# First feed-forward matrix of group 0 beside the attention of group 1, and earlier norms, in a two-layer hybrid encoder on 8 cores

## The chip, the cores and the metric

The kernel runs on the 8 cores of one Trainium2 chip, four to a die. Each core runs the same program on its own tokens and exchanges nothing. The time is that of the slowest core, in device microseconds (us); a comparison rests on several timed runs of each kernel, and the profile is of one more execution. Each core has TensorE (matmul), VectorE, ScalarE, GpSimd, a queue of DMAs that SyncE issues and one that GpSimd issues. Each engine works through its own instructions in order.

## The reference, cut to what matters

```python
def trunk(x, ...):                      # 2 layers
    for i in range(DEPTH):
        n = rms_norm(h, g_mix[i])
        if i == 0: y = attention_mixer(n, ...)   # qkv, q/k norm, window 128, w_o
        else:      y = gmlp_mixer(n, ...)        # u, v = gelu(n @ w_uv), spatial gating
        h = h + y
        n = rms_norm(h, g_ffn[i])
        h = h + square(relu(n @ ffn_w1[i])) @ ffn_w2[i]      # 1024 -> 4096 -> 1024
        gate = sigmoid(rms_norm(h, g_ple[i]) @ ple_w_gate[i])
        h = h + gate * (p[i] @ ple_w_proj[i])
```

A core has 2048 prompt tokens and 128 sample tokens (which attend to a cache). Model width is 1024, 16 query heads and 4 key heads of 64; a query tile of 128 tokens reads its own tile and the one before it.

## The kernel before, in words

The tokens run in two stages of 1024; a stage has group 0 and group 1 of 512 tokens (4 tiles of 128 each), and stage 1 also group 2, the 128 sample tokens. Activations lie transposed, with the 1024 features in 8 chunks of 128 partitions, so nearly all matmuls are 128x128 weights by 512 columns. One table, `ORDER`, lists every step of both stages, and all engines walk that one list and do what the step asks of them. `stage_order` (line 331) writes it. Steps named below: `sq`/`psq` a square of a norm on ScalarE or GpSimd, `nm` its sum over partitions by a matmul with ones (lines 933 and 961), `rs` the root (ScalarE), `ap` the norm applied by VectorE (line 1410); `kp`, `qp`, `vp` key, query and value projections (lines 997 and 1012), `hb` the norm of a head (line 1004 and after); `sc` one half of the scores of a tile and key head (lines 1024 and 1032, exponentials by ScalarE, line 1334), `pv` probabilities by values (line 1046, divided by VectorE, line 1455), `tr` the transposition of a finished tile (line 1088, copied by VectorE, line 1461); `ss` and `spv` the same for the samples; `wo` the output projection (line 1102, added to `h` on line 1475), `cp` the copy of `h` that the feed-forward part reads (line 1275); `w1` and `w2` the two feed-forward matrices (lines 1112 and 1122, `w1` through ScalarE on line 1341 and squared by VectorE on line 1488).

`merged` interleaves lists of steps by costs, in TensorE columns, so that they end together. In the attention part this mixes the attention of group 0 (tiles 0 to 3) with the projections of group 1, and the attention of group 1 (tiles 4 to 7) with the `wo` of group 0. Then comes the `wo` of group 1 (in stage 1 with the sample attention, and then that of group 2), and then `w1` for each of the 32 row blocks f, all groups in turn, `w2`, the gate and the second layer.

TensorE writes to 8 banks `pb0` to `pb7`. `tabulate` gives each step its bank; a bank is used again when ScalarE or VectorE has read it. Weights come in blocks of 1 MB through 6 slots, loaded by GpSimd's queue in a fixed rotation: a block is requested when the step that last reads the block 6 places before it is reached.

## Time and profile before

| | us |
|---|---|
| median of 3 runs | 2036.96 (2034.53 to 2198.08) |
| the profiled execution, time | 2037.76 |
| its span, slowest core | 2036.7 |
| spans of the 8 cores | 2027.8 to 2036.7 |
| TensorE busy | 1937.8 (95%) |
| VectorE, ScalarE, GpSimd busy | 866.9, 759.6, 296.9 |

All times of rows are from the span's start on the slowest core. On TensorE a matmul's row is longer than the distance to the next start, since matmuls are pipelined. Stage 0 begins its attention part at 0 and the first `w1` starts at 179.67 us; in stage 1 the attention part runs from 964.4 to 1141.6 us.

### The profile page before, as it was taken

Reading aid. Unit: us, or ns where it says so; the run is one execution under the profiler, and the core shown is the slowest. Engines: PE = TensorE matmul, PEld = TensorE weight load, DVE = VectorE, ACT = ScalarE, POOL = GpSimd, SP = SyncE. Lnnn points to the kernel's source line nnn. Section 1 sums busy time; section 2 is a strip of 40 time slices with the busy share of each in tenths; the row PEclk is TensorE's granted clock in tenths of the full one; section 3 lists DMA queues with packets and bytes.
Section 4 is the critical chain, followed back from the end, with each engine's and each line's share of the span. In section 5 each row is a group of like instructions: output and inputs, shape, how many; then the busy total and the mean of one; then the engine's idle time right before and its main releaser. Section 6 shows DMA issues by size and latency. Waiting matters only on the chain.

```text
span 2036.7 us, 34563 instructions; the slowest of 8 cores (2027.8 to 2036.7 us)
## 1 busy us (share of the span) xinstructions
PE 1937.8 (95%) x11570; PEld 1005.0 (49%) x11764; DVE 866.9 (43%) x1732; ACT 759.6 (37%) x1541; POOL 296.9 (15%) x351
## 2 busy tenths in 40 slices
PE   6889999999999999999798999999999999999998
PEld 2554444445554444444355555554565554555544
DVE  2444432376563134127445343226847631343226
ACT  4565321173332333114576533115643322432113
POOL 1212001130001200113301200112200012100110
PEclk9899999999999999999799999999999999999999
DMA  8723433334434534337423334331554334433312
GB/s 177 135 43 63 74 72 73 65 60 83 75 68 78 97 71 82 73 62 209 97 36 71 63 65 78 56 58 32 90 112 90 56 57 83 84 63 68 62 28 94
DMA packets 39139, 157.87 MB, mean 78 GB/s; under 512 B 6184, under 2 KB 10792, under 8 KB 28456
## 3 DMA queue, kind: packets, MB, share of 16 engines
q0 software_dynamic: 22784, 129.05, 35.4%
q1 hardware_dynamic: 16184, 26.60, 4.1%
q8 instruction: 100, 1.64, 0.3%
q14 instruction: 71, 0.58, 0.1%
HBM read 273.66 MB, written 11.80 MB: 140 GB/s over the span
## 4 chain that ended last, share of the span: by engine, by line
PE 86%; DVE 5%; issue 4%; ACT 3%; DMA 1%; POOL 1%; DVEq 0%; ACTq 0%; SPq 0%; another core or an unknown queue 0%; POOLq 0%
PE pb L1112 23%; PE pb L1122 22%; PE pb L1191 8%; PE pb L1169 8%; PE pb L1161 7%; PE pb L1147 4%; PE pb L997 4%; PE pb L1102 2%; DVE nT L1410 1%; PE pb L1024 1%; PE pb L1180 1%; PE pb L1032 1%; PE pb L1133 1%; DVE ad L1526 1%; PE pb L1012 1%
## 5 line engine op out<-in xcount | busy, mean ns | idle before, releaser
L1112 PE MATMUL pb<-nT,wr 128*128 128x512 bf16 (+1 forms) x2508 | 468.8, 346 | 3.5 <-DVE hT L1475 0.9
L1122 PE MATMUL pb<-arena,wr 128*128 128x512 bf16 (+1 forms) x2513 | 469.4, 346 | 2.5
L1112 PEld LDWEIGHTS pb<-nT,wr 128*128 128x128 bf16 x2560 | 229.1, 98 | 242.0 <-issue 0.8
L1122 PEld LDWEIGHTS pb<-arena,wr 128*128 128x128 bf16 x2560 | 229.1, 98 | 241.6
L1488 DVE TENSOR_TENSOR arena<-ad 128x512 bf16<-128x512 f32 x320 | 191.8, 616 | 284.7 <-ACT ad L1341 284.6
L1341 ACT ACTIVATE ad<-pb 128x512 f32<-128x512 f32 x320 | 163.7, 532 | 300.4 <-PE pb L1112 295.3
L1275 ACT ACTIVATE nT<-hT,cn_t 128x512 bf16<-128x512 f32 (+1 forms) x144 | 92.3, 646 | 342.0 <-DVE hT L1499 176.9
L1497 DVE TENSOR_TENSOR tp<-pb,rstd 128x512 f32<-128x512 f32 (+1 forms) x80 | 48.9, 612 | 340.1 <-PE pb L1122 339.9
L1169 PE MATMUL pb<-nT,wr 128*128 128x512 bf16 (+1 forms) x934 | 189.4, 346 | 1.3
L1161 PE MATMUL pb<-wr,nT 128*128 128x384 bf16 x1088 | 180.8, 329 | 3.8 <-ACT arena L1362 2.5
L1191 PE MATMUL pb<-arena,wr 128*128 128x512 bf16 (+1 forms) x944 | 177.6, 348 | 4.1 <-DVE arena L1578 2.1
L1207 ACT ACTIVATE sq<-hT 128x512 bf16<-128x512 f32 (+1 forms) x178 | 100.5, 567 | 189.3 <-DVE hT L1499 178.1
L1161 PEld LDWEIGHTS pb<-wr,nT 128*128 128x128 bf16 x1088 | 106.8, 99 | 77.0 <-issue 8.4
L1191 PEld LDWEIGHTS pb<-arena,wr 128*128 128x128 bf16 x960 | 86.1, 98 | 94.9 <-issue 5.7
L1614 POOL DMA_DIRECT2D wr<-w x64 | 34.9, 546 | 645.7 <-PE pb L1112 448.6
L1475 DVE TENSOR_TENSOR hT<-pb,hT 128x512 f32<-128x512 f32 (+1 forms) x80 | 48.7, 611 | 182.8 <-PE pb L1191 145.4
L1147 PE MATMUL pb<-nT,wr 128*128 128x512 bf16 (+1 forms) x625 | 125.5, 346 | 0.7
L1169 PEld LDWEIGHTS pb<-nT,wr 128*128 128x128 bf16 x960 | 83.2, 98 | 70.6
L1379 ACT ACTIVATE arena<-pb 128x512 bf16<-128x512 f32 (+1 forms) x120 | 63.5, 533 | 129.0 <-PE pb L1169 118.1
L997 PE MATMUL pb<-nT,wr 128*128 128x512 bf16 (+1 forms) x388 | 91.8, 370 | 13.2 <-DVE nT L1410 4.7
L1546 DVE SCALAR_TENSOR_TENSOR tp<-arena 128x384 bf16<-128x384 bf16 x136 | 74.2, 562 | 68.5 <-ACT arena L1364 54.8
L1573 DVE SCALAR_TENSOR_TENSOR tp<-pb,cn_t,bbc 128x512 bf16<-128x512 f32 (+1 forms) x120 | 80.4, 670 | 44.0 <-PE pb L1180 43.5
(157 smaller groups left out, 1755.8 us busy)
## 6 DMA issues: line engine op xcount, KB each, us to landing
wr<-w POOLq DMA_DIRECT2D x64, 1024.0 KB, 8.3
wr<-w_v POOLq DMA_DIRECT2D x16, 768.0 KB, 7.9
wr<-w_u POOLq DMA_DIRECT2D x16, 768.0 KB, 6.9
wr<-w_x POOLq DMA_DIRECT2D x16, 768.0 KB, 6.8
yT<-hT SPq DMA_DIRECT2D x34, 256.0 KB, 2.1
hT<-xT SPq DMA_DIRECT2D x32, 256.0 KB, 3.9
wr<-w_g POOLq DMA_DIRECT2D x8, 1024.0 KB, 8.3
wr<-w_q POOLq DMA_DIRECT2D x4, 1024.0 KB, 14.0
```

The lines of the kernel that those rows point to most:

```text
L997: ins = pe.matmul(out[:, i * n:(i + 1) * n], w[:, kc, f:f + 128], x, start=(kc == 0), stop=(kc == 7))
L1112: ins = pe.matmul(out[:, 0:n], w[:, kc, f % 4 * 128:(f % 4 + 1) * 128], nT[:, kc, t0:t0 + n], start=(kc == 0), stop=(kc == 7))
L1122: ins = pe.matmul(out[:, 0:n], w[:, f, :], hid[:, f, t0:t0 + n], start=(f == 0), stop=(f == 31))
L1147: ins = pe.matmul(out[:, i * n:(i + 1) * n], wg[:, kc, f:f + 128], nT[:, kc, t0:t0 + n], start=(kc == 0), stop=(kc == 7))
L1161: ins = pe.matmul(out[:, 0:384], nT[:, kc, t * 128:(t + 1) * 128], w[:, kc, :], start=(kc == 0), stop=(kc == 7))
L1169: ins = pe.matmul(out[:, 0:n], w[:, kc, j * 128:(j + 1) * 128], nT[:, kc, t0:t0 + n], start=(kc == 0), stop=(kc == 7))
L1191: ins = pe.matmul(out[:, 0:n], w[:, f, :], prd[f // 3][:, f % 3, t0:t0 + n], start=(f == 0), stop=(f == 23))
L1207: act.activation(sqr[(i - 1) % 3][:, 0:n], src, AF.Square).then_inc(sqs, 1)
L1275: act.activation(nT[:, c, t0:t0 + n], hT[:, c, t0:t0 + n], AF.Copy, scale=cnt[:, g:g + 1]).then_inc(nas, 1)
L1341: act.activation(r[:, 0:n], pb[b][:, 0:n], AF.Relu).then_inc(ev[b], 1)
L1488: dve.tensor_tensor(hid[:, f, t0:t0 + n], r[:, 0:n], r[:, 0:n], ALU.mult).then_inc(hids, 1)
L1573: dve.scalar_tensor_tensor(sg[:, 0:n].rearrange("p (t i) -> p t i", i=i), x, cnt[:, CN_VG + cc:CN_VG + cc + 1], bias, ALU.mult, ALU.add).t ...
```

## The change

In the attention part of both stages:

- Group 0's `wo` and all 32 of its `w1` now stand beside the attention of group 1 and its `wo`, instead of after them. They use banks 0 and 1 by turns; the `wo` of groups 1 and 2 moves to banks 6 and 7, which `pv` and `tr` use too. The remaining `w1` (groups 1 and 2) follow with the full pool of banks.
- Those later `w1` start with the row blocks whose weights are still there (28 to 31, 24 to 27, 20 to 23, 16 to 19) and read 0 to 15 from blocks that are loaded a second time, under the names `c00` to `c03`: 4 blocks more in each stage, 8 in all (142 for 134).
- The norm of group 1 is threaded into the projections of group 0: in stage 0 two sums (`nm`) from the fifth query projection on, where before they stood in the attention; in stage 1 from the first key projection on, where before group 2's norm stood first. Group 2's norm moves into the attention, with two squares of 128x512 on GpSimd instead of eight of 128x128.
- In stage 1 the projections of group 2 and the sample attention move forward, the former beside tiles 2 and 3, the latter beside tiles 4 and 5. The `wo` of group 2 stands among the `w1`.
- The product of spatial weights and mask (`WtT`) moves from after tile 7 to the end of tile 0's scores. The weight slots are chosen by which block is read last, and several buffers move in the arena (`otok` into `bbc`, `hid` and `qT` split by group).

```diff
@@ stage_order
-        out += flat(qkv_bundles(0, 0, 512))
-        rest = [(slot, 1600) for slot in pooled_norm(0, "n0", 1)]
+        out += flat(threaded(qkv_bundles(0, 0, 512), doubled(pooled_norm(0, "n0", 1)), 9))
+        rest = []
     else:
-        qkv = threaded(qkv_bundles(st, 0, 512), doubled(pooled_norm(st, "n0", 2)), 0)
-        out += flat(threaded(qkv, pooled_norm(st, "n0", 1), 4))
-        rest = []
+        out += flat(threaded(qkv_bundles(st, 0, 512), pooled_norm(st, "n0", 1), 0))
+        rest = [(slot, 600) for slot in pooled_norm(st, "n0", 2)]
...
-    out += merged((attn_bundles(st, range(0, 4) if st else (1, 2, 3, 0)), 58000), (rest, 74000 if st else 98000))
-    wo, wait = wo_bundles(st, 0, 512)
-    if last:
-        wo = qkv_bundles(st, 2, 128) + wo
-    out += merged((attn_bundles(st, range(4, 8)), 58000), (wo, 45000 if last else 33000))
...
+        out += flat(merged((attn[:cut], 58000), (rest + later[:4] + halo + later[4:], 98000)))
+        out.append(("spatial", st))
+    else:
+        out += flat(merged((attn[:cut], 58000), (later[:3] + rest + later[3:] + qkv_bundles(st, 2, 128), 82000)))
+    out += flat(attn[cut:drain])
...
+    ahead, wait = wo_bundles(st, 0, 512)
+    first = [([("w1", st, 0, f, 0)], 4096) for f in range(32)]
+    ahead = ahead + [([], PAUSE)] + first[:1] + [(wait, 0)] + first[1:2] + [([], PAUSE)] + first[2:]
+    behind, wait = wo_bundles(st, 1, 512)
+    attn = attn[drain:-1] + [([], PAUSE)] + attn[-1:]
+    if last:
+        more, wait2 = wo_bundles(st, 2, 128)
+        more = [([], PAUSE)] + [(x[0] + y[0], 1024) for x, y in zip(more[::2], more[1::2])] + [([], PAUSE), (wait2, 0)]
+        attn = alongside(attn[:40], sample_bundles(st) + more) + attn[40:]
+    behind = attn + [([], 2 * PAUSE)] + behind
+    out += flat(alongside(ahead[:-2], behind) + ahead[-2:])
+    out.append(("rejoin", st))
+    steps, tails = ffn_steps(st, 0, [[], wait], range(1, ng))
@@ tabulate
         elif k == "wo":
-                take(s[:4], [0, 1])
+                take(s[:4], [6, 7] if s[2] else [0, 1])
         elif k == "w1":
-            pool = [0, 1, 2, 6, 7] + ([5] if st == 0 or s[2] else [])
-            take(s, pool)
+            if s[2]:
+                pool = [0, 1, 2, 6, 7] + [5]
+            take(s, pool if s[2] or s[4] else [0, 1])
@@ f_order, weights_of
+    if l == 0 and gi:
+        return list(range(28, 32)) + list(range(24, 28)) + list(range(20, 24)) + list(range(16, 20)) + list(range(16))
-        return ["a%d%d" % (s[2], s[3] // 4)]
+        return ["%s%d%d" % ("c" if s[2] == 0 and s[4] and s[3] < 16 else "a", s[2], s[3] // 4)]
```

What moves on TensorE, first in stage 0 at the end of group 0's projections and the start of its attention. `tp` by `ones_d` is the sum `nm` of group 1's norm, `nT` by `wr` a query projection, `wr` by `nT` a value projection. Before:

```order
L997 MATMUL pb<-nT,wr 128x512 x4
L1004 MATMUL pb<-sq,blk 128x512 x2
L1024 MATMUL pb<-bias,identb 128x512
L1032 MATMUL pb<-arena 128x128 x4
L1024 MATMUL pb<-bias,identb 128x512
L1032 MATMUL pb<-arena 128x128 x4
L961 MATMUL pb<-tp,ones_d 128x512
L1024 MATMUL pb<-bias,identb 128x512
```

Now:

```order
L1048 MATMUL pb<-nT,wr 128x512 x4
L1012 MATMUL pb<-tp,ones_d 128x512 x2
L1055 MATMUL pb<-sq,blk 128x512 x2
L1075 MATMUL pb<-bias,identb 128x512
L1083 MATMUL pb<-arena 128x128 x4
L1063 MATMUL pb<-wr,nT 128x256 x8
```

The eight sums have left the scores and stand between the query projections; the first value projection of group 1 comes after one half of scores instead of after eleven.

Second, on TensorE in stage 0, the end of the attention of group 1 (`pb<-arena 128x65` is `pv`, `identb,arena` or `identb,bbc` is `tr`, `arena,wr` is `wo`, `nT,wr` is `w1`). Before:

```order
L1032 MATMUL pb<-arena 128x128 x4
L1046 MATMUL pb<-arena 128x65 x16
L1102 MATMUL pb<-arena,wr 128x512 x4
L1046 MATMUL pb<-arena 128x65 x8
L1088 MATMUL pb<-identb,arena 128x128 x8
L1102 MATMUL pb<-arena,wr 128x512 x20
L961 MATMUL pb<-sq,ones_d 128x512
L1102 MATMUL pb<-arena,wr 128x512 x48
```

Now:

```order
L1163 MATMUL pb<-nT,wr 128x512 x8
L1097 MATMUL pb<-arena 128x65 x16
L1163 MATMUL pb<-nT,wr 128x512 x8
L1097 MATMUL pb<-arena 128x65 x8
L1163 MATMUL pb<-nT,wr 128x512 x16
L1139 MATMUL pb<-identb,bbc 128x128 x8
L1163 MATMUL pb<-nT,wr 128x512 x32
L1153 MATMUL pb<-arena,wr 128x512 x4
```

Eight `w1` of 8 matmuls now lie around the last `pv` and the last `tr`, where a single half of a `wo` was.

Third, on TensorE at the end of group 0's projections in stage 1. Before:

```order
L961 MATMUL pb<-tp,ones_d 128x512
L1004 MATMUL pb<-sq,blk 128x512 x2
L1024 MATMUL pb<-bias,identb 128x512
L1032 MATMUL pb<-arena,khal 128x128
L1032 MATMUL pb<-arena 128x128
L1032 MATMUL pb<-arena,khal 128x128
L1032 MATMUL pb<-arena 128x128
L1012 MATMUL pb<-wr,nT 128x256 x8
```

Now:

```order
L1012 MATMUL pb<-tp,ones_d 128x512
L1048 MATMUL pb<-nT,wr 128x512 x4
L1055 MATMUL pb<-sq,blk 128x512
L1048 MATMUL pb<-nT,wr 128x512 x8
...
L1048 MATMUL pb<-nT,wr 128x512 x4
L1055 MATMUL pb<-sq,blk 128x512 x2
L1075 MATMUL pb<-bias,identb 128x512
```

The last sum of group 1's norm stood right ahead of the attention; now it has four query projections, 32 matmuls, behind it.

## Rows read from the trace of the kernel before

**Rows 1.** The page, parts 1 and 2.
```profile
PE 1937.8 (95%) x11570; PEld 1005.0 (49%) x11764; DVE 866.9 (43%) x1732; ACT 759.6 (37%) x1541; POOL 296.9 (15%) x351
...
PE   6889999999999999999798999999999999999998
...
PEclk9899999999999999999799999999999999999999
```

**Rows 2.** Windows of stage 0: length, busy us (x instructions) per engine, clock, DMA share, GB/s.
```profile
51.30:70.30 19.00, 11.72 (x95) 6.33 (x96) 10.90 (x19) 9.78 (x27) 10.86 (x12) 0.88 0.75 171
115.20:128.10 12.90, 7.63 (x53) 4.78 (x55) 4.20 (x12) 4.85 (x13) 0.32 (x1) 0.74 0.44 83
128.10:158.10 30.00, 28.40 (x328) 18.75 (x333) 16.05 (x50) 22.13 (x66) 5.76 (x5) 1.00 0.01 2
158.10:169.30 11.20, 7.83 (x44) 3.75 (x42) 7.36 (x17) 3.87 (x10) 3.23 (x2) 0.85 0.00 0
```

**Rows 3.** The same, stage 1.
```profile
1001.60:1020.00 18.40, 11.51 (x63) 6.87 (x63) 7.55 (x11) 8.69 (x22) 6.50 (x6) 0.63 0.99 170
1050.30:1062.10 11.80, 7.47 (x114) 5.74 (x114) 7.08 (x24) 6.98 (x21) 0.00 (x0) 1.00 0.00 1
1062.10:1082.50 20.40, 16.59 (x202) 13.80 (x201) 6.84 (x25) 12.23 (x37) 1.62 (x3) 0.83 0.55 96
1082.50:1110.00 27.50, 24.28 (x257) 15.44 (x263) 15.45 (x48) 19.03 (x52) 5.76 (x5) 1.00 0.29 61
1131.30:1141.60 10.30, 7.67 (x78) 6.30 (x77) 3.77 (x10) 6.99 (x19) 5.44 (x8) 0.83 0.01 2
```

**Rows 4.** Timeline of TensorE: start, length, instruction, [idle before <- releaser]. Dense stretch of tile 5.
```profile
128.50 0.38 PE L1024 MATMUL pb<-bias,identb 128*128 128x512 bf16 x1
128.72 0.39 PE L1032 MATMUL pb<-arena 128*128 128x128 bf16 x4
128.94 0.41 PE L1046 MATMUL pb<-arena 128*128 128x65 bf16 x8
129.19 0.38 PE L1024 MATMUL pb<-bias,identb 128*128 128x512 bf16 x1
```

**Rows 5.** Chain of waits, two consecutive pieces of the first feed-forward matrix.
```profile
186.93 10.74 PE pb L1112 x49
197.72 10.74 PE pb L1112 x49
```

**Rows 6.** Timeline of TensorE, end of tile 0 and of tile 7 in stage 0.
```profile
120.46 1.01 PE L1088 MATMUL pb<-identb,arena 128*128 128x128 bf16 x8 [2.98 <-DVE arena L1455]
...
123.38 1.48 PE L1102 MATMUL pb<-arena,wr 128*128 128x512 bf16 x3 [1.05 <-issue]
...
161.82 1.01 PE L1088 MATMUL pb<-identb,arena 128*128 128x128 bf16 x8 [1.33 <-DVE arena L1455]
```

**Rows 7.** Timeline of TensorE, stage 1: the first scores and values of group 1.
```profile
1003.06 0.38 PE L1004 MATMUL pb<-sq,blk 128*128 128x512 bf16 x1 [1.41 <-ACT ad L1305]
1007.78 0.37 PE L1012 MATMUL pb<-wr,nT 128*128 128x256 bf16 x1 [2.63 <-DVE nT L1410]
```

**Rows 8.** ScalarE by shape, whole span: count | busy us, mean ns | idle before.
```profile
L1341 ACT ACTIVATE ad<-pb 128x512 f32<-128x512 f32 x256 | 152.8, 597 | 300.4 <-PE pb L1112 295.3 <-remote 3.5 <-DVE arena L1488 1.7
L1207 ACT ACTIVATE sq<-hT 128x512 bf16<-128x512 f32 x150 | 92.3, 618 | 184.6 <-DVE hT L1499 178.1 <-DMA hT<-xT 6.5
L1275 ACT ACTIVATE nT<-hT,cn_t 128x512 bf16<-128x512 f32 x112 | 79.8, 719 | 339.5 <-DVE hT L1499 175.7 <-DVE hT L1475 163.6
L1334 ACT ACTIVATE arena<-pb 128x256 bf16<-128x256 f32 x256 | 77.5, 389 | 24.9 <-PE pb L1032 24.6
```

**Rows 9.** Timeline of VectorE, group 1's norm applied in stage 0.
```profile
62.05 4.54 DVE L1410 SCALAR_TENSOR_TENSOR nT<-hT,cn_t,rstd 128x512 bf16<-128x512 f32 x4
67.39 2.73 DVE L1410 SCALAR_TENSOR_TENSOR nT<-hT,cn_t,rstd 128x512 bf16<-128x512 f32 x4
```

**Rows 10.** Timeline of GpSimd beside it.
```profile
62.20 2.51 POOL L1658 TENSOR_TENSOR tp<-arena 128x512 bf16<-128x512 f32 x2
```

**Rows 11.** Timeline of VectorE, the spatial weights of stage 0.
```profile
165.59 2.35 DVE L1468 TENSOR_TENSOR WtT<-arena 128x1024 bf16<-128x1024 f32 x2
```

**Rows 12.** The page, part 6: weight loads.
```profile
wr<-w POOLq DMA_DIRECT2D x64, 1024.0 KB, 8.3
```

More of the change, by code:

```diff
@@ L23 @@
 NWB = 6
+PAUSE = 4096
 SLOT = 4096
@@ L193, in sample_bundles, with cost_of, alongside, wo_bundles @@
     return out
-def wo_bundles(st, gi, n, wait=()):
+def cost_of(bundles):
+    return sum(cost for _, cost in bundles)
+def alongside(*parts):
+    return merged(*[(p, cost_of(p)) for p in parts if p])
+def wo_bundles(st, gi, n):
     out = []
@@ L348, in stage_order @@
     later = qkv_bundles(st, 1, 512)
+    attn = attn_bundles(st, (1, 2, 3, 0, 4, 5, 6, 7) if st == 0 else range(8))
+    cut = next(i for i, (steps, _) in enumerate(attn) if steps[0] == ("sc", st, 4, 0, 0))
+    drain = 1 + next(i for i, (steps, _) in enumerate(attn) if steps[0] == ("tr", st, 0 if st == 0 else 3))
     if st == 0:
-        halo = [(slot, 600) for slot in pooled_norm(0, "nh", "h")] + qkv_bundles(0, "h", 128, halo=True)
-        later = later[:4] + halo + later[4:]
-    rest += later
@@ L472 @@
 VG = Count()
+NV = Count()
 TSTAT = Count()
```

186 lines of the change are left out of this document (108 added, 78 removed).

## Prediction

> **What bounds the kernel now.** I read the page first. TensorE is busy 95% of the span and its slices (of 50.9 us) fall below 9 in the first three and in the 20th and 22nd only [rows 1]. The granted clock is lowest in the second and the 20th. Everywhere else it runs at the rate of its columns: 49 or 50 matmuls of 512 in 10.79 us, 0.216 us each, at full clock [rows 5]. So the only time to be had is idle or half-clocked TensorE time, and it lies in the attention parts of the two stages, which the change rewrites.
>
> I then cut both attention parts into stretches and took from each the idle time (length less busy) and the time lost to the clock, (1 - clock) x length, which is exact where the engine works through the stretch and too high where it idles [rows 2, 3]:
> - stage 0: 7.3 and 2.3 us in 51.3 to 70.3; 5.3 and 3.4 in 115.2 to 128.1; 1.6 and 0 in 128.1 to 158.1; 3.4 and 1.7 in 158.1 to 169.3;
> - stage 1: 6.9 and 6.8 in 1001.6 to 1020.0; 4.3 and 0 in 1050.3 to 1062.1; 3.8 and 3.5 in 1062.1 to 1082.5; 3.2 and 0 in 1082.5 to 1110.0; 2.6 and 1.8 in 1131.3 to 1141.6.
>
> The sum is 57.9 us, the most that this change can return from these stretches. Note the third stretch: 30 us of group 1's attention beside `wo` in which TensorE idles only 1.6 us. The attention as such is already dense; the holes are at its ends.
>
> **Prices.** At full clock half a score step starts 0.44 us before what follows it (0.22 for the bias matmul, 0.22 for four of 128 columns), `pv` takes 0.25 [rows 4]. A `w1` or a `wo` is 8 matmuls, 1.73 us [rows 5]. ScalarE pays 0.30 us an exponential (77.5/256), so 0.61 us for half a score step, 0.60 for a `w1`, 0.62 + 0.72 for square and copy of a `wo` [rows 8]. Moved `w1` cost TensorE what they cost before, 64 x 1.73 = 110.7 us. They pay by what they cover.
>
> **Stage 0, norm of group 1 (stretch 51.3 to 70.3).** The eight sums (8 x 0.216 = 1.7 us) move between query projections. GpSimd's square takes about 1.25 us (2.51/2 [rows 10]), two of them per projection of 1.73 us + 0.43 of sums + 0.22 of head norm, 2.4 us: it just keeps pace, so I charge nothing. The roots then follow the last head norms, and the first value projection still waits for all 8 applications, with one half of scores ahead of it instead of eleven; so most of the idle time stays. What goes is the waiting between sums, and the slow half of the applications. Four took 4.54 us, the other four 2.73 [rows 9]; the slow four lie over GpSimd's two squares of the halo [rows 10], which in the new order come before. The Trainium skill (SBUF — State Buffer, "SBUF: two separate sides") says that a VectorE operation with two SBUF inputs and a GpSimd operation that reads SBUF exclude each other for the whole instruction; by it the overlap costs the whole squares, 2.5 us, where the rows show 1.81. I take 5 us for the stretch (1.8 of it from this, 3.2 from the sums' waits), bounds 0 and 9.6, the stretch's whole loss.
>
> **Stage 0, end of tile 0 (115.2 to 128.1).** Here `tr` waits 2.98 us for the last division, then `wo` 1.05 us for the copy [rows 6]. Now seven half scores of tile 4 stand between the last `pv` steps and that `tr`, but `wo` follows `tr` at once, so its 1.05 us stay, and the mask product, 2.35 us of VectorE [rows 11], stands ahead of the last two divisions. ScalarE bounds what is pure attention: 14 halves x 0.61 = 8.5 us against 14 x 0.44 = 6.2 on TensorE. I take 2 us of the 8.7, bounds -3 (mask product and ScalarE's surplus all exposed) and 8.7.
>
> **Stage 0, end of tile 7 (158.1 to 169.3).** `tr` waits 1.33 us, at half clock (8 of 128 columns in a row of 1.01 us) [rows 6]. Eight `w1`, 13.8 us, now lie around it. All 5.1 us go; the clock has no hole to fall in. Bounds 3 and 5.1.
>
> **Stage 1, norm of group 1 (1001.6 to 1020.0).** The applications took eight times 0.68 us (2.73/4 [rows 9]), 5.5 us, after the last sum. Now four query projections, 6.9 us, are behind that sum. They cover them and the 2.63 us wait [rows 7]; the 1.41 us for the last head norm stays [rows 7]. Of 13.7 us I take 9, since half-clock loss is counted in part twice where TensorE idles; bounds 5 and 12. Moving group 1's squares forward puts them beside group 0's applications: minus 1 us, at most the two squares, 2.5.
>
> **Stage 1, tiles 3 and 4 (1050.3 to 1082.5).** Group 2's projections now fill tile 3's end, but the first query step still waits in banks 0 and 1 for the key's norm. 11.6 us of loss; I take 5, bounds 0 and 9.
>
> **Stage 1, the rest.** 2 of the 3.2 us of 1082.5 to 1110.0 and 4 of the 4.4 us of the last stretch, where `wo` of group 2 ran alone and now lies among `w1`. Bounds 2 and 7.
>
> **What is new.** Beside tiles 4 and 5 of stage 1 ScalarE has about ten score halves (6.1 us), eight squares and copies (10.7 us) and the eight sample halves, bounded from below by 4.9 and from above by 9.7 (four of up to 0.30 each): 22 to 27 us, and TensorE has 13.8 of `wo`, 18 halves of 0.44 and some 3 of `pv`, 25 us. That is balanced, not covered: minus 2, bounds 0 and 5. The first `w1` of each stage waits for the eighth copy behind exponentials, 0.5 us each: minus 1.
>
> **Edits at no cost.** Eight blocks more of weights: in the new passes of group 1 a slot comes free every four `w1`, 6.9 us, against 8.3 us from issue to landing [rows 12], but each block is asked for 20 `w1`, 34 us, ahead. If that lead were gone, 1.4 us a block. The cache loads and clears on GpSimd move ahead of group 2's two squares, which nothing on TensorE needs before six half scores are through. The `bbc` load on SyncE's queue now follows tile 7's `tr`; its reader is the second layer.
>
> **The sum.** 5 + 2 + 5.1 + 9 - 1 + 5 + 6 - 2 - 1 = 28.1 us. The profiled execution took 2037.8 us for a span of 2036.7 and stands 0.8 above the median of 2037.0; so 2009.7, I say **2010 us**, 1.3% less than the median.
>
> **The rivals.**
> - *Two banks.* (slower) All moved `w1` alternate between banks 0 and 1, read by ScalarE, which also has the exponentials. If a `w1` finds up to four exponentials and a square and copy ahead (2.5 us) plus its own 0.60, against 1.73 of the other bank's matmuls, it waits 1.4. For: ScalarE is busy 22.1 of 30 us in the stretch beside `wo`. Against: `wo` used the same two banks there and TensorE idled 1.6 us in all [rows 2]. One 0.60 us wait for each of 64 gives 2010 + 38 = 2048; 1.4 each, the far end, 2100. It decides from 0.44 us a `w1` on (28/64); 2% slower would need 1.1 us (68/64).
> - *The clock keeps falling.* Idle time shrinks, but enough holes stay (the one after the norm in stage 0, `tr` to `wo` twice) that TensorE is granted half speed as often, now over `w1`. The clock is 19.5 of the 57.9 us, a third, so a third of my gain is not had, 9 us: 2019.
> - *All holes close.* The whole 57.9 us less the 3 of new waits: 1983. Against: stage 0's value projection is still paced by the applications.
> - *Weights late.* 8 blocks at 1.4 us in each stage: 22 us, 2032. Against: the 34 us lead.
> - That the change does not do what it says I exclude: the order of instructions shows it.
>
> **How the numbers follow.** My forecast 55% (gain 20 to 38, so 2000 to 2018), the clock 20%, two banks 13%, all holes 9%, weights 3%. With every low bound at once the gain is -1.5 us, with every high one 50, so 2039 and 1987; they will not all fall on one side. I cut half of the last case below and about half of two banks above: 1997 to 2031. A measurement tells about 2% from no change, so faster by over 2% means under 1996.2 and slower above 2077.7. Faster: the all-holes case, 9%. Slower: the far end of two banks, 4%. The rest, 87%, is within.
>
> **What would show it.** In the profile after, the stage 1 stretch of the value projections of group 1 has no row waiting for `nT` longer than 1 us; no `tr` of tile 7 waits; the granted clock is 1.00 through the last third of both attention parts; no `w1` row waits for ScalarE by more than 0.5 us; the first value projection of group 1 in stage 0 still waits over 4 us in all. The chain of waits should hold less of VectorE than its 5%. I am wrong if TensorE's idle time falls by less than 15 us, or if many `w1` rows show ScalarE as what they wait for.

## The result, and the profile after

The changed kernel takes 2015.45 us (median of 4 runs, 2014.72 to 2015.86). Beside runs of the kernel before on the same chip the ratio is 0.9899, with a 95% interval of 0.9887 to 0.9912: 1.0% faster, some 21 us. (Of the four runs of the kernel before that stood beside it two were disturbed, above 2190 us; all ratios and times below leave such runs out.) I forecast 2010, and "no change within 2%" with 87%.

The page of the profile after, its span and parts 1, 2 and 4:

```profile
span 2013.1 us, 34892 instructions; the slowest of 8 cores (2008.5 to 2013.1 us)
...
PE 1935.1 (96%) x11764; PEld 999.7 (50%) x11764; DVE 869.9 (43%) x1732; ACT 760.3 (38%) x1541; POOL 298.8 (15%) x353
...
PE   6899999999999999998889999999999999999998
...
PEclk9899999999999999999899999999999999999999
...
PE 87%; DVE 5%; issue 3%; ACT 3%; DMA 1%; POOL 0%; DVEq 0%; ACTq 0%; SPq 0%; POOLq 0%
```

Against [rows 1] TensorE's busy time fell by only 2.7 us, its idle time from 98.9 to 78.0 us (2036.7 - 1937.8 and 2013.1 - 1935.1). The 20th slice has left 7 of the clock's tenths for 8.

The windows of TensorE in both attention parts after (length, busy us, granted clock, DMA share, GB/s), to be held against [rows 2, 3]; the rows from 985.80 on are of stage 1:

```profile
50.50:70.00 19.50, 14.52 (x111) 0.74 1.00 158
70.00:90.00 20.00, 19.54 (x171) 1.00 0.73 133
113.00:125.00 12.00, 9.69 (x75) 0.86 0.00 0
125.00:155.00 30.00, 30.00 (x261) 1.00 0.11 19
155.00:170.00 15.00, 14.59 (x122) 1.00 0.56 108
985.80:1000.00 14.20, 10.75 (x85) 0.76 1.08 152
1030.00:1045.00 15.00, 10.91 (x123) 0.77 0.49 94
1045.00:1065.00 20.00, 16.91 (x186) 1.00 0.73 109
1065.00:1100.00 35.00, 35.00 (x357) 1.00 0.15 23
1100.00:1115.00 15.00, 13.35 (x131) 1.00 0.53 92
1115.00:1130.00 15.00, 12.87 (x114) 1.00 0.43 72
```

With `w1` between the steps of attention TensorE works 30.00 of 30 and 35.00 of 35 us, at 1.00. What is left lies at the norm of group 1 in each stage (0.74, 0.76), at group 2's projections (0.77) and at the end of tile 0 (0.86).

**Four stretches.** One core hides much: the cores differ by up to 9 us in the first attention part, since the clock does not fall on all of them alike. So I cut every run of all eight cores at the same four instructions, here those of the changed kernel's core 1 (first key projection, first `w2` of stage 0, first head norm of stage 1, first `w2` of stage 1):

```profile
20.17 2.29 PE L1048 MATMUL pb<-nT,wr 128*128 128x512 bf16 x5 [5.50 <-DMA wr<-w_kv]
...
274.29 1.89 PE L1174 MATMUL pb<-arena,wr 128*128 128x512 bf16 x8
...
963.11 0.38 PE L1055 MATMUL pb<-sq,blk 128*128 128x512 bf16 x1 [1.43 <-ACT ad L1357]
...
1240.91 2.32 PE L1174 MATMUL pb<-arena,wr 128*128 128x512 bf16 x10
```

The medians over the eight cores, in us, of the profiled execution of each kernel (the last column is the median span, to which the first key projection's start, 20 us, belongs too; medians of parts need not add up exactly):

| kernel | attention 0 | to stage 1 | attention 1 | to the end | span |
|---|---|---|---|---|---|
| before | 267.1 | 685.4 | 289.9 | 770.6 | 2033.3 |
| changed | 254.7 | 686.7 | 277.9 | 771.9 | 2012.2 |
| `w1` undone, both stages | 258.1 | 685.9 | 282.5 | 769.2 | 2017.7 |
| `w1` undone, stage 1 | 254.3 | 686.0 | 284.3 | 769.8 | 2015.2 |
| norms undone, both | 261.0 | 687.0 | 287.1 | 772.1 | 2027.9 |
| norm undone, stage 0 | 260.3 | 686.8 | 278.0 | 772.1 | 2017.2 |
| group 2 in three banks | 254.8 | 687.8 | 275.6 | 771.9 | 2010.6 |
| a unit of scores before `wo` | 251.7 | 686.7 | 274.5 | 771.9 | 2004.6 |
| values held back | 252.4 | 687.5 | 277.8 | 772.1 | 2009.7 |
| norms earlier | 255.0 | 687.1 | 280.0 | 772.1 | 2013.9 |
| other banks at the seam | 255.4 | 685.7 | 280.9 | 771.3 | 2013.3 |
| all blocks twice | 254.4 | 686.8 | 278.1 | 772.1 | 2011.8 |
| rings turned back | 255.2 | 686.1 | 278.5 | 769.1 | 2010.1 |
| four edits | 249.3 | 685.6 | 271.7 | 771.2 | 1998.9 |
| four edits, two units | 249.1 | 686.4 | 277.0 | 771.3 | 2004.2 |
| three edits | 249.2 | 685.8 | 271.5 | 770.6 | 1998.3 |
| three edits, turned back | 249.7 | 685.9 | 271.5 | 769.1 | 1996.2 |

The change took 12.4 us out of the first attention part and 12.0 out of the second, and gave 2.6 back in the two other stretches, where TensorE's order is the old one but for two sums of group 2's norm at the very end of the first: 21.8 together, as the spans say (21.1).

One limit of this cut: the border at the first head norm of stage 1 moves. In the kernel before, the stretch to stage 1 is 685.4 us on core 0 and 689.8 on core 4, and attention 1 290.0 and 285.7; the two together are 975.3 to 975.6 on all eight. Together they are 964.7 in the changed kernel.

How each attention part loses its time, again as medians of the cores: TensorE's idle time, and the clock's loss by (1 - clock) x length.

| kernel | attention 0: idle, clock | attention 1: idle, clock |
|---|---|---|
| before | 21.4, 10.2 | 23.5, 10.2 |
| changed | 14.1, 6.8 | 19.4, 3.4 |
| `w1` undone, both stages | 16.4, 6.8 | 20.5, 6.8 |
| `w1` undone, stage 1 | 13.8, 6.8 | 20.3, 8.5 |
| norms undone, both | 16.9, 9.4 | 24.0, 10.2 |
| norm undone, stage 0 | 16.8, 8.5 | 19.3, 3.4 |
| group 2 in three banks | 13.8, 6.8 | 16.4, 3.4 |
| a unit of scores before `wo` | 12.5, 5.1 | 15.4, 3.4 |
| values held back | 12.4, 6.8 | 16.3, 6.8 |
| norms earlier | 15.0, 5.1 | 19.6, 5.1 |
| other banks at the seam | 14.3, 5.1 | 18.3, 6.8 |
| four edits | 11.1, 5.1 | 11.7, 3.4 |
| four edits, two units | 11.0, 5.1 | 15.6, 5.1 |

### The profile page after: what moved, and what is told of

Read it like the earlier page. It is cut to its first block, busy times and chain, and to the rows that moved or that the text cites. A ratio compares the mean times of both kernels' runs of the same rounds, so it can differ in the third digit from the quotient of the medians.

```text
span 2013.0 us, 34892 instructions; the slowest of 8 cores (2008.5 to 2013.1 us)
## 1 busy us (share of the span) xinstructions
PE 1934.8 (96%) x11764; PEld 997.0 (50%) x11764; DVE 869.8 (43%) x1732; ACT 758.3 (38%) x1541; POOL 299.7 (15%) x353
## 4 chain that ended last, share of the span: by engine, by line
PE 87%; DVE 5%; issue 3%; ACT 3%; DMA 1%; POOL 0%; DVEq 0%; SPq 0%; ACTq 0%; POOLq 0%
PE pb L1163 23%; PE pb L1174 23%; PE pb L1243 9%; PE pb L1221 8%; PE pb L1213 8%; PE pb L1199 4%; PE pb L1048 3%; PE pb L1153 3%; DVE nT L1462 1%; PE pb L1083 1%; PE pb L1075 1%; PE pb L1232 1%; DVE ad L1584 1%; PE pb L1185 1%; PE pb L1097 1%
## 5 line engine op out<-in xcount | busy, mean ns | idle before, releaser
L1163 PE MATMUL pb<-nT,wr 128*128 128x512 bf16 (+1 forms) x2560 | 480.5, 347 | 2.5 <-ACT rstd L1334 1.8
L1546 DVE TENSOR_TENSOR arena<-ad 128x512 bf16<-128x512 f32 x320 | 198.8, 639 | 302.8 <-ACT ad L1393 302.8
L1393 ACT ACTIVATE ad<-pb 128x512 f32<-128x512 f32 x320 | 163.5, 531 | 280.7 <-PE pb L1163 279.3
L1221 PE MATMUL pb<-nT,wr 128*128 128x512 bf16 (+1 forms) x960 | 191.9, 347 | 0.0
L1199 PE MATMUL pb<-nT,wr 128*128 128x512 bf16 (+1 forms) x640 | 128.1, 347 | 0.0
L1674 POOL DMA_DIRECT2D wr<-w x72 | 39.4, 547 | 587.9 <-PE pb L1163 398.7
L1048 PE MATMUL pb<-nT,wr 128*128 128x512 bf16 (+1 forms) x400 | 91.8, 361 | 13.7 <-DVE nT L1462 5.4
L1734 POOL TENSOR_TENSOR rstd<-rstd,sq 128x512 f32<-128x512 f32 (+1 forms) x66 | 67.8, 1027 | 236.4 <-ACT sq L1259 236.1
## 6 DMA issues: line engine op xcount, KB each, us to landing
wr<-w_q POOLq DMA_DIRECT2D x4, 1024.0 KB, 14.3
```

The source lines that it names most:

```text
L1048: ins = pe.matmul(out[:, i * n:(i + 1) * n], w[:, kc, f:f + 128], x, start=(kc == 0), stop=(kc == 7))
L1163: ins = pe.matmul(out[:, 0:n], w[:, kc, f % 4 * 128:(f % 4 + 1) * 128], nT[:, kc, t0:t0 + n], start=(kc == 0), stop=(kc == 7))
L1199: ins = pe.matmul(out[:, i * n:(i + 1) * n], wg[:, kc, f:f + 128], nT[:, kc, t0:t0 + n], start=(kc == 0), stop=(kc == 7))
L1221: ins = pe.matmul(out[:, 0:n], w[:, kc, j * 128:(j + 1) * 128], nT[:, kc, t0:t0 + n], start=(kc == 0), stop=(kc == 7))
L1393: act.activation(r[:, 0:n], pb[b][:, 0:n], AF.Relu).then_inc(ev[b], 1)
L1546: dve.tensor_tensor(hidg[gi][:, f, :], r[:, 0:n], r[:, 0:n], ALU.mult).then_inc(hids, 1)
```

## Experiments: which half of the change is worth what

The first edit undoes one half of the change and the third the other; the second and the fourth undo the same in one stage alone.

**`w1` undone.** The order of the change, but for

```
+    ahead, wait0 = wo_bundles(st, 0, 512)
+    out += flat(merged((attn[drain:], 54000), (ahead, 33000)))
+    behind, wait = wo_bundles(st, 1, 512)      # norm tail of group 0 after its second block
+    ...
+    steps, tails = ffn_steps(st, 0, [[], wait])   # all groups, each block once
```

> The changed kernel with the feed-forward part alone undone in both stages: wo of group 0 beside tiles 4 to 7, then wo of group 1, then w1 of all groups together, each block of weights loaded once; the norms stay threaded as in the change. Theory (the two halves of the change each close their own holes; from the windows of both traces the w1 half is worth 5.4 us of idle and 1.7 of clock in stage 0 and 3.0 and 1.8 in stage 1): some 12 us of the 21 come back, 2027 us, ratio to the kernel before 0.995. Rival (the gain is the norms' alone, and w1 beside attention only moves work): within 3 us of the changed kernel, 2015 to 2018, 0.990.

Measured: 2022.5 us, ratio 0.9927 (0.9906 to 0.9949).

> The same undone in stage 1 alone. Theory: the last stretch of stage 1 gets its idle time and half clock back, 4 to 5 us more than the changed kernel, 2020 us, ratio 0.992. Rival (in stage 1 ScalarE is balanced against TensorE beside tiles 4 and 5, and two banks and eight more blocks of weights cost what w1 covers): no slower than the changed kernel, 2012 to 2016, 0.989 or less.

Measured: 2018.0 us, 0.9904 (0.9888 to 0.9920). So `w1` beside attention is worth 7.1 us (2022.5 - 2015.5), 2.6 of it in stage 1, or 5.7 by the ratios, which take out the difference between chips. That is well under the 12 us expected. The tables show why it is less than the holes it closes: it takes 3.4 us out of attention 0 and 4.6 to 6.4 out of attention 1 (there 1 us of idle time and the rest clock), but the tail is 2.1 to 2.7 us longer with it than without (771.9 against 769.8 and 769.2). Some 1.5 us of that are the clock's, as shown under the turned rings. The rival of a change that only moves work is out. That of a stage 1 where it costs as much as it covers is not: the 2.6 us of stage 1 (0.9904 against 0.9899) lie within the intervals, and only the stretches speak for a net gain.

**The norms undone.**

```
-        out += flat(threaded(qkv_bundles(0, 0, 512), doubled(pooled_norm(0, "n0", 1)), 9))
-        rest = []
+        out += flat(qkv_bundles(0, 0, 512))
+        rest = [(slot, 1600) for slot in pooled_norm(0, "n0", 1)]
-        out += flat(threaded(qkv_bundles(st, 0, 512), pooled_norm(st, "n0", 1), 0))
+        out += flat(threaded(qkv_bundles(st, 0, 512), pooled_norm(st, "n0", 1), 4))
```

Not shown: in stage 0 the cost of a step of the halo's norm in `merged` goes from 1600 to 600, and the sums of group 1's norm take bank 2.

> The changed kernel with the place of the norms of group 1 alone undone: in stage 0 beside the first scores again, in stage 1 four steps later again; w1 stays beside the attention. Theory: 4.5 us come back in stage 0 and 4 to 6 in stage 1, 2024 to 2026 us, ratio 0.995. Rival (not additive: in stage 0 the clock falls once after the norm anyway, and the first value projection waits for the applications anyway): 2018 or less.

Measured: 2030.0 us, 0.9965 (0.9951 to 0.9978).

> The norm of group 1 undone in stage 0 alone. Theory: 4.5 us more than the changed kernel (2.8 of idle and 1.7 of clock by the windows), 2020 us, ratio 0.992; the rest of the difference of the kernel with both norms undone belongs to stage 1. Rival: under 1 us, since the wait for the applications is still there in the changed kernel.

Measured: 2023.4 us, 0.9930 (0.9912 to 0.9948). The norms are the larger half, 14.6 us (2030.0 - 2015.5; 13.4 by the ratios), more than I expected here. The times put 7.9 of them into stage 0 and 6.6 into stage 1, each with an interval of some 4 us; the stretches, which are steadier, 5.6 (260.3 - 254.7) and 9.1 (287.1 - 278.0), and I go by these. So the rival falls. But the 9.1 are not all the norm's. With the norm undone all eight cores have the low clock some 50 us later too, round group 2's projections, and of the changed kernel's only cores 1 and 4. The slowest core with both norms undone, and core 0 of the changed kernel:

```profile
1030.00:1065.00 35.00, 30.88 (x308) 0.90 0.24 46
```

```profile
1030.00:1065.00 35.00, 27.58 (x315) 1.00 0.57 103
```

Cores 1 and 4 of the changed kernel, with 0.90 there, have 280.7 us in attention 1; against them the norm is worth 6.4 us. `w1` undone in stage 1 splits in the same way: four cores with 0.90 have 286.3, 5.6 more than 280.7, and the four without a fall at group 2's wait 281.8 to 282.4, some 4.3 more than the 277.8 of such cores in the changed kernel. So in stage 1 the halves share a fall of the clock and are not simply additive.

What I had overlooked shows in the windows of the kernel with both norms undone:

```profile
51.00:72.00 21.00, 12.67 (x98) 0.86 0.57 115
72.00:92.00 20.00, 19.04 (x160) 0.80 0.70 115
```

A hole also costs behind itself: the 20 us after it are dense and at 0.80, 4.0 us. The kernel before had the same in a stretch that I had not cut:

```profile
70.30:90.00 19.70, 18.69 (x154) 0.77 0.76 124
```

By (1 - clock) x length the two stretches lose 2.3 + 4.5 = 6.8 us to the clock before. In the changed kernel the fall comes earlier and ends earlier: 5.1 us in 50.5 to 70, none in 70 to 90.

## Experiments: where the missing microseconds went

**Group 2 in three banks.** In stage 1 the changed kernel has this row of TensorE:

```profile
1039.53 1.87 PE L1048 MATMUL pb<-nT,wr 128*128 128x128 bf16 x16 [3.48 <-DVE arena L1492]
```

It is group 2's first query step, waiting for the key's norm to leave its bank; what follows it runs at half clock (sixteen matmuls of 128 columns in 1.87 us, 1.05 at full clock), hence the 0.77. The edit, with a ring of its own:

```
-  take(s[:4], ... [0, 1] if s[2] == 2 else pool)
+  take(s[:4], ... [0, 1, 2] if s[2] == 2 else pool, "g2" if s[2] == 2 else None)   # and the same for vp
```

> The changed kernel with group 2's projections of stage 1 in banks 0, 1 and 2 by turns, in place of 0 and 1, so that the first query step no longer waits for the key's norm to leave its bank; nothing else differs, the order of instructions is the same on every engine. Theory (the 5 us that the forecast took for tiles 3 and 4 did not come because this wait stayed, 3.5 us, and with it the half clock behind it, 3.4): 3 to 6 us faster than the changed kernel, 2010 to 2012 us, and the windows of tiles 3 and 4 lose their 0.77. Rival (the query steps then wait one step later, for the same norm, or the value projection's next user waits): within 1 us of the changed kernel, with the wait under another row.

Measured: 2013.9 us, 0.9885 (0.9868 to 0.9902). The same row and its window after the edit:

```profile
1043.90 1.05 PE L1048 MATMUL pb<-nT,wr 128*128 128x128 bf16 x16 [0.57 <-DVE arena L1492]
```

```profile
1032.00:1045.00 13.00, 11.73 (x154) 1.00 0.21 31
```

The wait and the half clock are gone, attention 1 is 2.3 us shorter, less than the 3 to 6 expected. The other cores of the changed kernel tell why: here core 0, which waits as long and keeps its clock.

```profile
1030.00:1045.00 15.00, 10.92 (x144) 1.00 0.25 36
```

The half clock was a matter of core 1, whose row is shown (and of core 4), and I had priced it for all of them. The time alone, 1.6 us less, lies within its interval; row and stretch carry the verdict. Idle time in attention 1 is 3.0 us less (16.4 for 19.4).

In this run and the next three the stretch to stage 1 also holds two falls of the clock to 0.81 over 15 us each on cores 4 to 7; the 687.8, 687.5 and 687.1 of that column say nothing about the edits.

**A unit of scores before `wo`.** `wo` followed the transposes of group 0's last tile at once, waiting 1.37 us in stage 0 and 1.05 in stage 1 for their copy.

```
-    drain = 1 + next(...)      # bundles of attention that come before wo begins
+    drain = 4 + next(...)
```

> The changed kernel with one more unit of scores (two halves and a pv) of tile 4 between the transposes of the last tile of group 0 and the first wo, in both stages, so that the copy of the transposes is covered. Theory: the 1.37 us (stage 0) and 1.05 us (stage 1) go, 2 us faster than the changed kernel, 2013 to 2014. Rival (ScalarE bounds what is pure attention, so three more steps in it open as much elsewhere): within 1 us.

Measured: 2012.5 us, 0.9877 (0.9854 to 0.9900); attention 0 is 3.0 us shorter, attention 1 3.4. More than both theories had. In stage 0 the stretch from 104 to 125 now has the clock at 1.00 where 113 to 125 had 0.86, so the 1.4 us hole had cost as much again behind itself: by the medians 1.6 us of idle time and 1.7 of clock are gone. In stage 1 two waits that I had not connected with it went too. The changed kernel has

```profile
1056.99 1.02 PE L1153 MATMUL pb<-arena,wr 128*128 128x512 bf16 x4 [1.05 <-DVE arena L1513]
...
1109.18 0.61 PE L1153 MATMUL pb<-arena,wr 128*128 128x128 bf16 x8 [1.65 <-DVE hT L1530]
...
1127.29 0.41 PE L1097 MATMUL pb<-arena 128*128 128x65 bf16 x8 [2.13 <-DVE bbc L1507]
```

and with the unit in place only one of the three places still waits, 0.34 us:

```profile
1107.88 0.61 PE L1153 MATMUL pb<-arena,wr 128*128 128x128 bf16 x8 [0.34 <-DVE hT L1530]
```

The merge deals attention and `wo` in proportion to what is left of each, so three steps less shift every later pair. That this shift is what removed the two waits is read from the rows, not tested by itself.

**Values held back.**

```
-        rest = []
+        rest = [([], 5000)]        # stage 0; ([], 3000) ahead of the values of stage 1
```

> The changed kernel with the first value projection of group 1 held back: three more halves of scores stand ahead of it in stage 0, two more in stage 1. The norm's place is as in the change. Theory (the value projection is paced by the applications and, in stage 1, by the query head norms behind them, 3.7 and 2.8 us, and scores can cover that): 3 to 5 us faster than the changed kernel, 2011 to 2012. Rival (ScalarE needs 0.61 us for each half where TensorE needs 0.44, and its head norm and roots come first, so the wait moves to the scores): within 1.5 us.

Measured: 2013.9 us, 0.9885 (0.9866 to 0.9905). Attention 0 is 2.3 us shorter, attention 1 unchanged (277.8). In stage 1 the scores do cover the wait, 3.1 us of idle time less, but the clock takes it back, 6.8 us lost for 3.4. So the theory of the cover holds in both stages, its gain in stage 0 alone.

**Norms earlier.**

```
-        doubled(pooled_norm(0, "n0", 1)), 9)
+        doubled(pooled_norm(0, "n0", 1)), 8)
-        pooled_norm(st, "n0", 1), 0)
+        pooled_norm(st, "n0", 1)[:6] + doubled(pooled_norm(st, "n0", 1)[6:]), 0)
```

> The changed kernel with both norms of group 1 a little earlier: in stage 0 from the eighth bundle of group 0's projections in place of the ninth, in stage 1 the last three sums, the roots and the applications two a bundle. Theory (what is left of the stretch after the norm is the distance from the applications to the first value projection): 2 us in each stage, 2011 us. Rival (in stage 0 the squares wait for x of group 1, which landed at 36 us, in stage 1 the applications push back the query head norms on VectorE, 0.68 us each): no faster than the changed kernel, 2015 to 2018.

Measured: 2017.6 us, 0.9905 (0.9888 to 0.9922): the rival. Attention 0 is the same (255.0), attention 1 2.1 us longer. TensorE has a new wait in that stretch, a query projection of group 0 that waits for its bank behind them:

```profile
988.73 1.02 PE L1048 MATMUL pb<-nT,wr 128*128 128x512 bf16 x4 [2.49 <-DVE arena L1483]
```

It takes the place of the changed kernel's 2.82 us wait of a value projection behind the same head norms, so the idle time stays (19.6 for 19.4); most of the 2.1 us is clock, 5.1 us lost for 3.4.

**All blocks twice.**

```
-    if l == 0 and gi: return list(range(28, 32)) + ... + list(range(16))
+    return list(range(32))
-    "c" if s[2] == 0 and s[4] and s[3] < 16 else "a"
+    "c" if s[2] == 0 and s[4] else "a"
```

> The changed kernel with group 1's w1 pass in the natural order of its blocks and all eight blocks of w1 loaded twice in each stage in place of four (8 MB more in all). Theory (weights are asked for 34 us ahead and the queue is idle half the time): the same as the changed kernel within 1 us. Rival (every block more costs its landing time beyond its lead, 1.4 us): 11 us slower, 2026.

Measured: 2015.7 us, 0.9903 (0.9884 to 0.9923), every stretch as in the changed kernel within 0.3 us. The only weights that TensorE waits for are the first ones of the program. Late weights are out.

**Other banks at the seam of the stages.** The first key projection of stage 1 on TensorE, in the kernel before and in the changed one:

```profile
964.37 0.38 PE L997 MATMUL pb<-nT,wr 128*128 128x512 bf16 x1 [0.61 <-DVE nT L1410]
```

```profile
949.31 1.01 PE L1048 MATMUL pb<-nT,wr 128*128 128x512 bf16 x2 [3.63 <-DVE ad L1572]
```

Before, it waits for its own norm, after, for the bank of the last gate product. No step moved; the rings did. Group 0's 32 `w1` now have banks 0 and 1 of their own and no longer count in the ring of the other passes, so everything behind them has other banks. (The rows are of the slowest core of each kernel.)

```
+RG1 = [6, 2, 7, 0, 1]
-  take(s[:4], [0, 1, 2, 6, 7] if s[2] == 0 else ...)
+  take(s[:4], (RG1 if st else [0, 1, 2, 6, 7]) if s[2] == 0 else ...)   # and the same for vp
```

> The changed kernel with group 0's projections of stage 1 taking their banks in another order (6, 2, 7, 0, 1 in place of 0, 1, 2, 6, 7 by turns), so that the first key projection of stage 1 finds a bank that was free long before. Nothing moves in the order of instructions. In the kernel before that projection had the bank of the last gate product but one, in the changed kernel, whose 32 w1 of group 0 no longer count in the ring of the other passes, that of the last one, and it waits 3.6 to 5.3 us for it. Theory (part of what the change gives back outside the attention parts is this shift): the wait goes, and the stretch from the first w2 of stage 0 to the first head norm of stage 1 is 1 to 2 us shorter than the 686.7 of the changed kernel (median of the cores); 2014 us. Rival (the projection is paced by the applications of its norm on VectorE anyway): the wait goes under another row and that stretch stays within 0.5 us.

Measured: 2017.3 us, 0.9905 (0.9887 to 0.9922). The stretch to stage 1 is 1.0 us shorter, as the theory has it, but attention 1 is 3.0 longer. No new wait does that: its idle time is 1.1 us less. The clock does, 6.8 us lost for 3.4 on all eight cores (280.6 to 281.0 us, the level of the changed kernel's cores 1 and 4). One place is again group 2's wait, as long as before; here the slowest core of this run, and core 0 of the changed kernel:

```profile
1030.00:1050.00 20.00, 15.87 (x191) 0.91 0.48 85
```

```profile
1030.00:1050.00 20.00, 15.85 (x213) 1.00 0.44 83
```

Why the clock falls there on all cores with one order of banks and on two with the other stays open. A miss as an improvement.

**Rings turned back.** This gives every pass its old banks and leaves the projections' order alone:

```
         elif k == "rejoin":
             pool = [0, 1, 2, 6, 7] + ([5] if st == 0 else [])
+            ring[tuple(pool)] = ring.get(tuple(pool), 0) + 32
```

> The changed kernel with the rings of banks turned on by 32 after the attention part of each stage, as if group 0's w1 still counted in them, so that every pass outside the attention parts has the banks it had in the kernel before. The order of instructions is that of the change. Theory (what the change gives back outside the attention parts, 1.3 us between the first w2 of stage 0 and the first head norm of stage 1 and 1.3 after the first w2 of stage 1, is this turn): both are back at 685.4 and 770.6, and the kernel is 2 to 3 us faster than the changed one, 2013. Rival (stage 1's entry is paced by VectorE, and the tail's 1.8 us wait for the roots comes from somewhere else): both stretches stay within 0.5 us of the changed kernel.

Measured: 2012.4 us, 0.9887 (0.9872 to 0.9902). The tail falls from 771.9 to 769.1 us, the stretch to stage 1 from 686.7 to 686.1. The row group of `w1` (busy us, mean ns, idle before it) shows what the turn had cost in the tail, the changed kernel first:

```profile
L1163 PE MATMUL pb<-nT,wr 128*128 128x512 bf16 (+1 forms) x2560 | 480.5, 347 | 2.5 <-ACT rstd L1334 1.8
```

```profile
L1164 PE MATMUL pb<-nT,wr 128*128 128x512 bf16 (+1 forms) x2560 | 480.5, 347 | 0.9 <-DVE hT L1531 0.7 <-ACT ad L1394 0.3
```

One `w1` of the second layer of stage 1 had waited 1.8 us for its group's roots. So the turn is the cause of the 1.3 us that the change added to the tail. The other 1.5 of the 2.8 us are the clock's. Behind a wait of 2.5 us that all these kernels have 175 us after the first `w2` of stage 1, the clock falls on every core of the kernel before and of the changed one, and with the turned rings on two cores only, which have 770.6 us for 769.1. Core 1 of the changed kernel, and core 0 with the rings turned back:

```profile
1400.00:1480.00 80.00, 76.92 (x529) 0.98 0.62 107
```

```profile
1400.00:1480.00 80.00, 76.95 (x539) 1.00 0.63 107
```

At the seam the turn is not shown to cost anything. The wait for the last gate product's bank goes with it, but others, for the norm's applications, take its place, and the two stretches from the first `w2` of stage 0 to that of stage 1 are 965.2 us together, 964.7 in the changed kernel. The three edits below keep the wait, here on core 7 (3.2 to 4.0 us over the cores),

```profile
944.17 0.93 PE L1048 MATMUL pb<-nT,wr 128*128 128x512 bf16 x3 [3.66 <-DVE ad L1572]
```

and have 685.8 us in the stretch to stage 1 all the same (core 7 as well). What goes with the length of that stretch is the clock: in the changed kernel cores 1, 2 and 4 keep 1.00 over 420 to 445 us and take 685.5 to 685.9, the other five have 0.86 there and take 686.7 to 687.1.

## Experiments: a better version

> The changed kernel with four of the edits together: group 2 in banks 0, 1 and 2, one more unit of scores between the transposes and the first wo, three halves of scores ahead of group 1's first value projection in stage 0 alone, and the seam's banks. By the medians of the cores the single edits took 2.3 (stage 1), 3.0 and 3.4 (both stages) and 2.3 us (stage 0) from the attention parts. Theory (they close different holes and add up): 9 to 11 us less than the changed kernel, 2004 to 2007 us, ratio 0.984. Rival (they share the clock's fall and the holes move on): 2009 or more, no better than the unit of scores alone by more than 3.

Measured: 2002.1 us, 0.9831 (0.9815 to 0.9847). Against the changed kernel attention 0 gives 5.4 us (3.0 and 2.3 alone) and attention 1 6.2 (2.3 and 3.4 alone): the edits add, and the 3.0 us that the seam's banks had cost alone are not there. Its edits are those shown above, with `([], 0)` in stage 1 for the `([], 3000)`; the next has `drain = 7 + next(...)`.

> The same four edits with two units of scores between the transposes and the first wo in place of one. Theory (one unit, some 1.2 us of TensorE, already covers the copy of 1.4 us): within 1 us of the kernel with one unit. Rival (what the unit brought was not the copy's cover but more distance between wo and the last divisions): 2 us better again.

Measured: 2007.7 us, 0.9858 (0.9842 to 0.9873), 5.6 us slower, which neither theory had. Attention 0 is the same, attention 1 5.3 us longer. Near its end TensorE has these rows:

```profile
1106.35 0.61 PE L1154 MATMUL pb<-arena,wr 128*128 128x128 bf16 x8 [2.33 <-DVE bbc L1508]
1115.36 0.41 PE L1098 MATMUL pb<-arena 128*128 128x65 bf16 x8 [1.25 <-DVE hT L1531]
```

```profile
1100.00:1125.00 25.00, 21.16 (x171) 0.93 0.45 81
```

With one unit the same 25 us have 24.66 busy at 1.00. By the medians 3.9 us of idle time and 1.7 of clock are new. My reading, not tested by itself, is that the second unit takes attention from where it covered group 2's short `wo`.

> The four edits without the seam's banks: group 2 in banks 0, 1 and 2, one more unit of scores before the first wo, three halves of scores ahead of the first value projection in stage 0. The seam's order of banks alone made the attention part of stage 1 3.0 us longer and the stretch before it 1.0 shorter. Theory (it costs the same here): 1 to 2 us faster than with all four, 2000 to 2001. Rival (with group 2 in other banks the order no longer matters): 2003 to 2004, as the four without their gain at the seam.

Measured: 2001.7 us, 0.9829 (0.9816 to 0.9842): with group 2 in its own ring, attention 1 is 271.5 against 271.7, so the seam's order costs nothing any more. That is the rival's mechanism, though the gain at the seam that the rival had is not there either (685.8 against 685.6). It fits the reading above: with three banks group 2's long wait is gone, and the clock has no hole there to fall in.

> The three edits with the rings turned back as in the first of these. Theory (the turn's 2 to 3 us and the three edits add): 1998 to 2000 us, ratio 0.981. Rival: as the three edits.

Measured: 1999.3 us, 0.9820 (0.9807 to 0.9833), 1.8% faster than before and 0.8% faster than the change. Again the tail is 769.1, for 770.6, and that is all that the turn gives; the best version here, though the two intervals overlap.

## Why the prediction was right or wrong

**The verdict was wrong.** "No change within 2%" had 87%, yet the ratio is known to 0.13% and shows a gain of 1.0%. The step that failed is "a measurement tells about 2% from no change": my own sum, 28 of 2037 us, was ten times what the runs resolve, and all rivals but two banks gave a faster kernel as well. Chances worked out against that bound said nothing on the question of which sign it has. In the sum itself the step that failed is the term for tiles 3 and 4 of stage 1.

**The sum was too large.** 28.1 us forecast, 21 measured; the time, 2015.5, lies within the range. (Taken from the median of 2037.0 and not from the profiled execution, the sum would have given 2008.9.) Of the missing 7 us some 4 lie in attention 1 (16 forecast, 12.0 measured) and 2.6 outside the attention parts. By terms:

- *Stage 0*: 5 + 2 + 5.1 = 12.1 forecast, 12.4 measured. The norm's 5 are 5.6 by its own experiment, though my bound of 9.6 left out the half clock of 70.3 to 90.0. The first value projection is still paced by the applications; its eight waits for `nT` come to 3.7 us, not the over 4 that I had said.
- *The slow applications*, 1.8 us. Eight took 7.27 us in [rows 9]; now two take 1.81 and six 4.05, 5.86 together, 1.4 less. The timeline of VectorE in the changed kernel, stage 0 and then stage 1, and that of GpSimd beside it:

```profile
52.40 1.81 DVE L1462 SCALAR_TENSOR_TENSOR nT<-hT,cn_t,rstd 128x512 bf16<-128x512 f32 x2 [0.55 <-ACT rstd L1336]
...
54.78 4.05 DVE L1462 SCALAR_TENSOR_TENSOR nT<-hT,cn_t,rstd 128x512 bf16<-128x512 f32 x6
...
981.72 3.05 DVE L1462 SCALAR_TENSOR_TENSOR nT<-hT,cn_t,rstd 128x512 bf16<-128x512 f32 x2
...
985.36 1.40 DVE L1462 SCALAR_TENSOR_TENSOR nT<-hT,cn_t,rstd 128x512 bf16<-128x512 f32 x2
```

```profile
44.06 2.04 POOL L1725 TENSOR_TENSOR tp<-hT 128x512 bf16<-128x512 f32 x2 [0.34 <-PE pb L1012]
...
50.93 2.04 POOL L1722 TENSOR_TENSOR tp<-arena 128x512 bf16<-128x512 f32 x2
...
981.68 2.54 POOL L1722 TENSOR_TENSOR tp<-hT 128x512 bf16<-128x512 f32 x2
```

  A pair takes 1.40 us alone and 3.05 over the squares of group 2, 1.65 more. I had written that nothing on TensorE needs these squares; they cost all the same, by slowing the applications next to them, which group 1's values and the query head norms behind them need. The Trainium skill (SBUF — State Buffer, "SBUF: two separate sides") has the two exclude each other for a whole instruction. The trace agrees that they do not share freely: the two squares are held up as well, 2.54 us for the 2.04 of the pair at 44.06. By the rule, applied to two squares of that length, it would be some 2.0 us, the row has 1.65.
- *Stage 0, end of tile 7*: 5.1 forecast. The `tr` there waits no more and the clock is 1.00; but undoing `w1` in stage 0 gives back only 3.4 to 3.8 us: over-sized by 1.5. I had taken the term from the slowest core, core 4, and its 1.7 us of half clock were that core's alone; the other seven of the kernel before have 1.00 there, as core 0:

```profile
156.00:168.00 12.00, 8.86 (x52) 1.00 0.00 0
```

- *Stage 0, end of tile 0*: 2 forecast; what the norm and `w1` leave of the 12.4 is some 3, and idle time there fell from 5.3 to 2.3 us. The 1.05 us for the copy stayed, as I said (1.37), and the unit of scores shows that it was worth 3 us with its clock.
- *Stage 1, norm*: 9 - 1 = 8 forecast; 9.1 measured by the medians, 6.4 among cores that have the same fall of the clock at group 2. In the windows of the slowest cores, 13.7 us of loss before and 6.9 now (3.5 idle, 3.4 clock), it is 6.8. So it was sized about right or somewhat too high. No value projection waits for `nT`; one waits 2.82 us for a bank instead, behind the query head norms among the applications (L1483), and the clock of the stretch is 0.76, from 0.63. A wait that takes the place of the one removed, and I had not looked for it.
- *Tiles 3 and 4*: 5 forecast. This term failed, the largest miss of all. No run moves group 2 back by itself, so what its new place gave is a remainder. Norm and `w1` undone one at a time are worth 9.1 and 4.6 to 6.4 us of attention 1, 13.7 to 15.5 together, and the whole change only 12.0: by that account it cost 1.7 to 3.5 us. But both halves then contain the clock round group 2's wait; with 6.4 for the norm and 4.3 to 5.6 for `w1` the remainder is 0 to 1.3 us. Either way it lies well under 5. Its 3.48 us wait for the key's norm stood in my text as a fact, and I still took 5 between bounds of 0 and 9, with no end below nothing. The idle time of both stretches was 8.1 us before and is 7.2 after (4.1 and 3.1). One bank more gives 2.3 back.
- *The rest and what is new*: 6 - 2 - 1 = 3 forecast, 4.3 to 6.4 measured as `w1` in stage 1: too low. ScalarE's balance cost nothing that a row shows.
- *Not in the sum*: 1.3 us in the tail, shown to be the turn of the banks, and 1.3 in the stretch to stage 1, which go with a fall of the clock on five cores at 420 to 445 us and are not shown to be the turn's. "Moved `w1` cost TensorE what they cost before" was true of their columns and silent on their banks.

**The rivals.** Two banks: 64 `w1` ran beside attention, and all 320 together show 2.5 us of idle time, 1.8 of it for roots; the price was 0, and the mechanism is out. Weights late: out. The clock keeps falling: it did at the norms, at tile 0 and at group 2, each with holes of 1 us and more, but less than before (0.76 from 0.63 in stage 1's norm, 1.00 from 0.83 to 0.85 at both ends). Its loss in the two attention parts fell from 20.4 to 10.2 us by the medians, so it is not what took the missing 7 us there; outside them it may be 1.3 of them. All holes close: it did not happen, but three small edits and the turned rings took 16 us more, to 1999, so many of the holes were there to be had, at their own small causes.

**What would show it.** Held: clock 1.00 in the last third of both parts; no `tr` of tile 7 waits; no value projection of stage 1 waits for `nT` over 1 us; idle time down by 21 us, over the 15. Missed: a `w1` waits for ScalarE's roots by 1.8 us; the first value projection of group 1 in stage 0 waits 3.7 us, not over 4; VectorE still has 5% of the chain.

## What to carry to other kernels

When a list of moved steps also feeds a ring of banks, taking steps out of the ring turns it for everything behind; compare the banks at the seams, as the order of instructions is silent on them, and turn the ring back by the number taken out (here worth one wait, 1.3 us). Price a hole with the clock of the stretch behind it, not only by its idle time, and give a stretch its end where the clock is back at full. Take such prices from the median of the cores, not from the slowest one, and when a stretch has changed look at idle time and clock apart: a wait can go and the clock take its place. And measure a forecast against the interval that the runs give: a sum that is ten times that interval is a forecast of a sign.
